# Values of a two-layer encoder step turned by VectorE and a pass through DRAM, instead of by TensorE

### What does this kernel compute?

```python
z = jnp.einsum('btd,de->bte', x, w_in)
qa, ka, va, qb, kb, vb, fz, ga, gb = jnp.split(z, SPLIT_AT, axis=-1)
logf = jax.nn.log_sigmoid((fz + b_f).astype(jnp.float32))   # 8 heads
...
s = jnp.einsum('bhqd,bshd->bhqs', q, k) * SCALE             # branch B; branch A has a window and sinks
s = s + Ft[..., past:, None] - Ft[..., None, :]             # Ft: running sum of logf
p = jax.nn.softmax(s, axis=-1)
o = jnp.einsum('bhqs,bshd->bqhd', p, v)                     # contracts over tokens
# values and logf are also outputs, row by token
```

### What does the change do?

The four-place wait and the three products of a weight tile stay as they are. Each value tile is now read from its PSUM bank by one VectorE instruction that turns every 32x32 block within itself (v_turned). SyncE's queue, in front of the weight loads of units 6 and 18 to 21, writes the tile with four transfers to a DRAM scratch (v_rows), which puts the blocks in their turned places, and in front of the loads of units 8 and 19 to 22 reads it back into kv. GpSimd zeroes the unused half of the last token block of kv. logf is stored straight from its eight rows, element by element, without a transpose. ScalarE's copies of the value tiles, TensorE's transposes of them, VectorE's copies to kv, and both steps of logft are gone. The keys are transposed as before.

```diff
+        v_blocks = [stage[:, 1, 0:TOK], conv[:, 0, 0:TOK], conv[:, 1, 0:TOK], a_ext[:, 0, 4:EXT], a_ext[:, 1, 4:EXT]]
+        v_rows = nc.dram_tensor("v_rows", (DEPTH, len(V_TILES), TOK, P), F32, kind="Internal").ap()
...
@@ -122,7 +122,7 @@
 TILE = {t: n for n, t in enumerate(TILES)}
-BY_SCALAR = ("ka", "va", "qa", "kb", "vb", "qb", "ga", "gb", "gate")
+BY_SCALAR = ("ka", "qa", "kb", "qb", "ga", "gb", "gate")
 COPIED = {t: n + 1 for n, t in enumerate([t for t in TILES if t[0] in BY_SCALAR])}
@@ -150,12 +150,8 @@
 at_unit(4, "rope", 2)
-at_unit(9, "logft", 0)
-at_unit(4, "kv", 1)
 at_unit(5, "rope", 3)
 at_unit(6, "rope", 4)
-for _t in range(4):
-    at_unit(14 + _t, "kv", 6 + _t)
 for _p in range(PAIRS):
@@ -199,6 +195,10 @@
 KV_TILES = [("ka", 0), ("va", 0)] + [("kb", t) for t in range(4)] + [("vb", t) for t in range(4)]
+V_TILES = [1, 6, 7, 8, 9]
+
+V_AWAY = {6: 0, 18: 1, 19: 2, 20: 3, 21: 4}
+V_BACK = {8: 0, 19: 1, 20: 2, 21: 3, 22: 4}
 LANDED_INPUTS = 12
@@ -435,6 +434,7 @@
             return {"pa": (a_gated, n(l, i + 1, KC)), "pb": (b_gated, n(l, i + 1, KC)),
+                    "va": (v_turned, n(l, 1, 5)), "vb": (v_turned, n(l, i + 2, 5)),
                     "wo": (r_ready, n(l, i + 1, 2 * KC)), "down": (r_ready, n(l, KC + i + 1, 2 * KC)),
@@ -524,6 +520,27 @@
+            def blocks_away(l, k):
+
+                sp.wait_ge(v_turned, n(l, k + 1, len(V_TILES)))
+                sp.sem_inc(gate_pass, 1)
+                for a in range(4):
+                    sp.dma_start(v_rows[l, k, :, 32 * a:32 * (a + 1)].rearrange("(b i) j -> i b j", i=32),
+                                 v_blocks[k][32 * a:32 * (a + 1), :].rearrange("i (b j) -> i b j", j=32))\
+                        .then_inc(v_away[k], 16)
+
+            def values_back(l, k):
+
+                cols = slice(V_TILES[k] * P, (V_TILES[k] + 1) * P)
+                sp.wait_ge(v_away[k], 64 * n(l, 1, 1))
+                sp.sem_inc(gate_pass, 1)
+                if k == 0:
+
+                    sp.wait_ge(masks_ready, 1)
+                    sp.sem_inc(gate_pass, 1)
+                sp.dma_start(kv[:, 0:2, cols], v_rows[l, k, 0:TP].rearrange("(t p) d -> p t d", p=P)).then_inc(v_back[k], 16)
+                sp.dma_start(kv[0:TS, 2, cols], v_rows[l, k, TP:TOK]).then_inc(v_back[k], 16)
+
             def cached_values(l):
@@ -537,6 +554,10 @@
                         cached_values(l)
+                    if u in V_AWAY:
+                        blocks_away(l, V_AWAY[u])
+                    if u in V_BACK:
+                        values_back(l, V_BACK[u])
                     if UNITS[u] is None or (l, u) == (0, 0):
@@ -600,10 +621,6 @@
-                passed(logf_turned, n(l, 1, 1))
-                pool.dma_start(p_logf[l, 0].rearrange("(t p) h -> p t h", p=P), logf_t[:, 0:2, :]).then_inc(logf_stored, 16)
-                pool.dma_start(s_logf[l, 0], logf_t[0:TS, 2, :]).then_inc(logf_stored, 16)
-
                 def store_kv(dst_p, dst_s, f0, nf, window_only):
@@ -636,6 +653,13 @@
+                passed(z_ready, n(l, 1, 1))
+
+                if l == 0:
+                    pool.wait_ge(masks_ready, 1)
+                for f in V_TILES:
+                    ins = nc.gpsimd.memset(kv[TS:P, 2, f * P:(f + 1) * P], 0.0)
+                ins.then_inc(v_zeroed, 1)
                 passed(f_ready, n(l, 1, 1))
@@ -648,7 +672,14 @@
-                passed(kv_turned, n(l, 5, 5))
+                passed(logf_ready, n(l, 1, 1))
+                pool.dma_start(p_logf[l, 0].rearrange("t h -> h t"), logf[:, 0:TP],
+                               allow_slow_non_contiguous=True).then_inc(logf_stored, 16)
+                pool.dma_start(s_logf[l, 0].rearrange("t h -> h t"), logf[:, TP:TOK],
+                               allow_slow_non_contiguous=True).then_inc(logf_stored, 16)
+
+                for k in range(len(V_TILES)):
+                    passed(v_back[k], 32 * n(l, 1, 1))
                 store_kv(p_swa_v, s_swa_v, 1, 1, True)
@@ -814,14 +845,6 @@
                     done(mm)
-                elif kind == "logft":
-                    pe.wait_ge(logf_ready, n(l, 1, 1))
-                    b = claim(l, ("logft", 0))
-                    settled()
-                    for t in range(3):
-                        w = P if t < 2 else TS
-                        mm = turned(b[0:w, t * NH:(t + 1) * NH], logf[:, t * P:t * P + w])
-                    done(mm)
                 elif kind == "keys":
@@ -992,7 +1015,8 @@
                 pe.wait_ge(vcache_in, 32 * n(l, 1, 1))
-                pe.wait_ge(kv_turned, n(l, values_count(6 + p - 4) if fox else 1, 5))
+                pe.wait_ge(v_zeroed, n(l, 1, 1))
+                pe.wait_ge(v_back[p - 3 if fox else 0], 32 * n(l, 1, 1))
                 pe.wait_ge(turned_act, n(l, 2 * p + 2, 2 * PAIRS))
@@ -1122,18 +1146,10 @@
                     sc.copy(kT[:, 1 + i, 0:TOK], b[:, 0:TOK]).then_inc(copied, 1)
-                elif kind in ("ka", "va", "vb"):
+                elif kind == "ka":
                     b = tile_wait(l, (kind, i))
-                    k = 0 if kind == "ka" else value_stage(1 if kind == "va" else 6 + i)
-                    if kind == "vb":
-
-
-                        back = ("kv", 6 + i - 2) if i >= 2 else ("kv", 1)
-                        act.wait_ge(spare_done, spare(l, back)[1])
-                        act.wait_ge(roped, n(l, 1, 5))
-                    if kind == "ka":
-                        swap(l, 0, b, 1.0)
-                    sc.copy(stage[:, k, 0:TOK], b[:, 0:TOK]).then_inc(copied, 1)
+                    swap(l, 0, b, 1.0)
+                    sc.copy(stage[:, 0, 0:TOK], b[:, 0:TOK]).then_inc(copied, 1)
                 elif kind in ("ga", "gb"):
@@ -1400,6 +1416,10 @@
                         merged_lo(l, i - 1)
+                elif kind in ("va", "vb"):
+                    k = 0 if kind == "va" else i + 1
+                    b = tile_wait(l, (kind, i))
+                    ve.transpose(v_blocks[k], b[:, 0:TOK]).then_inc(v_turned, 1)
                 elif kind == "wo" or (kind == "down" and c == 2):
@@ -1517,6 +1537,7 @@
                     dve.wait_ge(log_ready, n(l, 1, 1))
+                    dve.wait_ge(rows_free, n(l, 1, 1))
                     ve.scalar_tensor_tensor(logf[:], fz[:], 0.0, fe[:], ALU.min, ALU.subtract).then_inc(logf_ready, 1)
@@ -1532,13 +1553,6 @@
                     ve.tensor_copy(fsum[:, 0:P], fsum[:, P:2 * P]).then_inc(f_ready, 1)
-                elif kind == "logft":
-                    b, v = spare(l, ("logft", 0))
-                    dve.wait_ge(spare_done, v)
-
-                    dve.wait_ge(rows_free, n(l, 1, 1))
-                    ve.tensor_copy(logf_t[:, 0:2, :], b[:, 0:2 * NH].rearrange("p (t h) -> p t h", t=2))
-                    ve.tensor_copy(logf_t[0:TS, 2, :], b[0:TS, 2 * NH:3 * NH]).then_inc(logf_turned, 1)
                 elif kind == "rope":
@@ -1556,14 +1570,6 @@
                     ve.tensor_tensor(out, roped_a[:], roped_b[:], ALU.add).then_inc(roped, 1)
-                elif kind == "kv":
-                    b, v = spare(l, ("kv", i))
-                    dve.wait_ge(spare_done, v)
-                    if i == 1:
-
-                        dve.wait_ge(masks_ready, 1)
-                    ve.tensor_copy(kv[:, 0:3, i * P:(i + 1) * P],
-                                   b[:, 0:3 * P].rearrange("p (t c) -> p t c", t=3)).then_inc(kv_turned, 1)
                 elif kind == "scores":
                     dve.wait_ge(masks_ready, 1)
                     if i >= 2:
```

More of the change, by code:

```diff
@@ L346, in build @@
         f_rows = nc.dram_tensor("f_rows", (DEPTH, NH, NF), F32, kind="Internal").ap()
+        v_rows = nc.dram_tensor("v_rows", (DEPTH, len(V_TILES), TOK, P), F32, kind="Internal").ap()
+        v_turned, v_zeroed = sem("v_turned"), sem("v_zeroed")
+        v_away = [sem(f"v_away{k}") for k in range(len(V_TILES))]
+        v_back = [sem(f"v_back{k}") for k in range(len(V_TILES))]
         f_stored = sem("f_stored")
@@ L411, in rstd_bank @@
             return bank[(TILE[("gate", 1)] + 1) % 4 if i == 0 else 3]
-        def values_count(i):
-            return 1 if i == 1 else i - 4
         def released(l, key):
@@ L421, in released @@
                     "forget": (z_ready, n(l, 1, 1)),
-                    "logft": (logf_turned, n(l, 1, 1)),
-                    "kv": (keys_turned, n(l, KEY_TILES.index(i) + 1, 5)) if i in KEY_TILES
-                    else (kv_turned, n(l, values_count(i), 5)), "tails": (tails_turned, n(l, 1, 1)),
+                    "kv": (keys_turned, n(l, (KEY_TILES + [i]).index(i) + 1, 5)), "tails": (tails_turned, n(l, 1, 1)),
                     "s2": (masked, n(l, 5 * i + 1, 5 * PAIRS)), "s0": (masked, n(l, 5 * i + 3, 5 * PAIRS)),
@@ L469, in build @@
         block = ctx.enter_context(nc.Block())
-        def value_stage(i):
-            return 1 if i == 1 else i % 2
         def spare(l, key):
@@ L837, in step @@
                         pe.wait_ge(copied, n(l, COPIED[KV_TILES[i]], N_COPIED))
```

(2 more changed lines are left out.)

### What did one profiled run look like?

One profiled execution on the slowest core, in us unless ns is written; L12 is line 12 of the kernel. 1 busy time (PEld: TensorE's weight loads), 2 busy tenths in 40 slices (PEclk: granted clock), 3 DMA queues, 4 the chain that ended last, 5 costly groups with the idle time before them and its releaser, 6 DMA issues.

```text
span 925.7 us, 16871 instructions
## 1 busy us (share of the span) xinstructions
PE 911.1 (98%) x6506; PEld 883.5 (95%) x6506; DVE 600.2 (65%) x1281; ACT 507.5 (55%) x968; POOL 72.2 (8%) x113
## 2 busy tenths in 40 slices
PE   8999999999999999999999999999999999999996
PEld 7989999999999999999989899999999999999996
DVE  5787554678866666545588665548878666665554
ACT  5765554545855555533398655545486565554331
POOL 4004120000100000000000233100010000001000
PEclk9999999999999999999999999999999999999999
DMA  9656454653554554555734645456526554557621
GB/s 234 161 156 173 136 148 112 168 152 114 164 166 139 158 158 136 148 150 152 174 95 121 176 128 153 119 144 168 147 91 195 159 155 138 155 148 195 172 84 58
DMA packets 258101, 136.60 MB, mean 148 GB/s; under 512 B 23006, under 2 KB 254489, under 8 KB 258022
## 3 DMA queue, kind: packets, MB, share of 16 engines
q1 hardware_dynamic: 253717, 125.15, 48.7%
q0 software_dynamic: 4144, 10.11, 3.8%
q10 hardware_dynamic: 160, 0.26, 0.1%
HBM read 131.03 MB, written 4.60 MB: 147 GB/s over the span
## 4 chain that ended last, share of the span: by engine, by line
PE 97%; DVE 2%; ACT 1%; issue 0%; DVEq 0%
PE bank L723 29%; PE bank L725 28%; PE bank L724 28%; PE bank L783 3%; PE bank L1015 2%; PE bank L739 1%; PE bank L743 1%; PE bank L740 1%; PE bank L988 1%; PE bank L985 1%; PE bank L974 1%; PE bank L1023 0%; PE bank L957 0%; DVE w_lo L1379 0%; DVE raw L1698 0%
## 5 line engine op out<-in xcount | busy, mean ns | idle before, releaser
L723 PE MATMUL bank<-act_hi,w_hi 128*128 128x320 f32 x1296 | 404.7, 312 | 1.1 <-DVE w_lo L1379 1.1
L725 PE MATMUL bank<-act_hi,w_lo 128*128 128x320 f32 x1296 | 400.4, 309 | 0.0
L724 PE MATMUL bank<-act_lo,w_hi 128*128 128x320 f32 x1296 | 400.4, 309 | 0.0
L1379 DVE TENSOR_TENSOR w_lo<-raw,w_hi 128x1024 fp32r<-128x1024 f32 (+1 forms) x235 | 285.0, 1214 | 94.2 <-ACT w_hi L1102 92.9
L1102 ACT CAST w_hi<-raw 128x1024 fp32r<-128x1024 f32 (+1 forms) x235 | 242.5, 1033 | 153.8 <-PE bank L725 146.4
L723 PEld LDWEIGHTS bank<-act_hi,w_hi 128*128 128x128 f32 x1296 | 243.3, 188 | 8.3 <-issue 5.2
L724 PEld LDWEIGHTS bank<-act_lo,w_hi 128*128 128x128 f32 x1296 | 243.4, 188 | 0.0
L725 PEld LDWEIGHTS bank<-act_hi,w_lo 128*128 128x128 f32 x1296 | 243.3, 188 | 0.0
L723 PE MATMUL bank<-h_hi,w_hi 128*128 128x320 f32 x352 | 108.9, 309 | 0.0
L725 PE MATMUL bank<-h_hi,w_lo 128*128 128x320 f32 x352 | 108.8, 309 | 0.0
L724 PE MATMUL bank<-h_lo,w_hi 128*128 128x320 f32 x352 | 108.8, 309 | 0.0
(11 more groups left out here) (231 smaller groups left out, 1011.6 us busy)
## 6 DMA issues: line engine op xcount, KB each, us to landing
raw<-in_w_in SPq DMA_DIRECT2D x59, 512.0 KB, 3.8
raw<-in_w_gate SPq DMA_DIRECT2D x44, 512.0 KB, 3.7
raw<-in_w_up SPq DMA_DIRECT2D x44, 512.0 KB, 4.4
raw<-in_w_down SPq DMA_DIRECT2D x32, 448.0 KB, 3.8
raw<-in_w_o SPq DMA_DIRECT2D x16, 512.0 KB, 4.0
raw<-in_w_down SPq DMA_DIRECT2D x16, 512.0 KB, 3.9
raw<-in_w_in SPq DMA_DIRECT2D x18, 256.0 KB, 5.3
raw<-in_w_pa SPq DMA_DIRECT2D x32, 128.0 KB, 3.1
```

Source lines behind the costliest of these rows:

```text
L723: pe.matmul(out, wh, hi[:, k0 + c, :], start=begin and c == 0, stop=False)
L724: pe.matmul(out, wh, lo[:, k0 + c, :], start=False, stop=False)
L725: mm = pe.matmul(out, wl, hi[:, k0 + c, :], start=False, stop=end and c == n_chunks - 1)
L1379: ve.tensor_tensor(w_lo[:, slot, :, :].rearrange("p c e -> p (c e)")[:, 0:w], raw[:, slot, 0:w], hi.bitcast(F32), ALU.subtract).then_inc(l ...
```

### What were the times without the change?

| | before |
|---|---|
| time, median of 3 runs | 929.77 us (927.9 to 930.64) |
| the profiled execution | 927.49 us, span 925.7 us |
| PE busy | 911.1 us (98%) |
| DVE busy | 600.2 us (65%) |
| ACT busy | 507.5 us (55%) |
| POOL busy | 72.2 us (8%) |
| chain that ended last | PE 97%, DVE 2%, ACT 1% |
| granted TensorE clock | 0.999 |
| DMA | 136.60 MB, 148 GB/s on average |

### What was expected?

TensorE was taken as the bound: 3.2 us off for value-tile transposes and 1.0 for logf, 4.2 in all, with 0.3 allowed for small delays. The forecast was 925.9 us, range 923.5 to 929.3.

### Faster or slower?

The kernel needs nearly the same time, 0.41% more.

The changed kernel takes 932.05 us (median of 15 runs, 930.08 to 936.58) against 928.28 us before (15 runs, 927.31 to 930.68): a ratio of 1.0041, 95% interval 1.0032 to 1.005. It is slower by 3.8 us, where 925.9 us was forecast.

A forecast was written before the change was run, and what follows sets the result against it.

The forecast's parts named there:

- TensorE as the bound: Whole kernel: TensorE is busy for 98% of the span and carries 97% of the chain of waits, at full clock.
- the sum of what leaves it: On TensorE: value-tile transposes, 0.32 us a tile, 3.2 us in all, plus logf's turning, 1.0 us; 4.2 us off.
- The tightest is vb3 ... nothing stalls: At unit 22's load: vb3's write has about 7.9 us and takes up to 6; 0.3 us allowed for small delays.
- The window of vb3: From vb3's turning, done about 83.6 us, to ScalarE's split of unit 22 at 95.34; the write has about 7.9 us.
- The way to the other side: Units 21 to 24: 128-byte writes take 15 us or more, weights come late; about 934 us; slower had chance 0.13.

### Why was the prediction wrong?

**The main cause.** The changed kernel is slower because SyncE's in-order queue waits, ahead of the weight load of unit 6, until VectorE has turned the first value tile, and VectorE turns it only behind its list at the head of the layer. The wait is 32.8 us in the two layers; the loads of units 6 and 7 go late (33.80 us instead of 19.48 for unit 6 in layer 0), and TensorE stands for 5.97 us that it did not stand before. This is shown by moving that one tile's write from ahead of the load of unit 6 to ahead of that of unit 9, and its reading back from place 8 to 12 of the queue, with all transfers kept: TensorE's waits for w_lo fell from 7.1 to 1.1 us and the time from 932.05 us (932.92 on the same chip) to 923.73 us, which is 0.9961 of the kernel before (0.9945 to 0.9977). With the reading back alone moved, it stayed at 932.11 us.

**TensorE as the bound, and the sum of what leaves it: right.** The prediction had 0.32 us for each of ten value tiles, for the transposes that leave TensorE, and 0.5 us a layer for the forget logs, 4.2 us. With the wait out of the way the kernel is 927.92 - 923.73 = 4.2 us faster than before. By place, from the starts of the same products in the traces before and after the move, the logs gave 0.61 us a layer and a tile 0.32 to 0.36.

**The step that failed: "The tightest is vb3 ... nothing stalls".** Of the five waits a layer that the change puts into SyncE's queue, the prediction checked one, that of vb3, the last value tile of branch B; it called this one the tightest and allowed 0.3 us for all delays. TensorE stood for 5.97 us more, at the wait for va, which it had not checked. The window of vb3 held: its trip ended, and the load of unit 22 left at 92.94 us for a rounding at 98.85. The price of a wait in this queue was not set by its length but by what the loads behind it had in hand. The four tiles of branch B made SyncE wait for 22.8 us, and no product was late for it. At the head of a layer VectorE, ScalarE and TensorE have little in hand: in layer 0 of the kernel before, the remainder of unit 7 is started at 39.36 us and takes 1.22, and the products of that unit start at 41.52, a slack of 0.9 us, of which the transposes of va that are gone take 0.3. The load of unit 6 came late enough that ScalarE's rounding of unit 7 slipped by 3.1 us (42.21 - 36.01, less the 3.1 us by which this trace is late from its start), and a slip of 3.1 us against 0.6 us in hand leaves about 2.5; TensorE stood for 2.33.

**The way to the other side: the shape was right, the place and the cause were not.** The prediction feared late weights behind a slow write in 128-byte pieces at units 21 to 24. The weights were late, but at units 6 and 7, and behind a wait for VectorE. That its 934 us for this case lies near the measured 932.05 is luck, since the cause was another. The writes landed in a median of 1.7 to 3.7 us, and the wait for a landed write was 2.0 us of SyncE's time in all. The Trainium skill, on the page "VectorE: DVE Perf Modes", section "The three transpose paths", says that VectorE turns 32x32 blocks only, and warns that a DMA copy that transposes by strides can be 19 times slower than the DMA's own transposing path, where the innermost stride of its destination is large. The first is what this kernel does, in 0.51 us a tile. The second is not shown either way, since no run uses that path; the transfers here move whole runs of 32 elements and land in the times above.

**A cost that the prediction did not have: the clock.** From 6.0 us of stall less 4.2 of gain one would expect some 1.8 us, not 3.8 (5.0 on the chip of the later runs). Three traces have the wait: two of the changed kernel, and one with only the reading back of va moved. In two of them TensorE's granted clock fell to 0.50 as it stood ahead of unit 7 in layer 1 or as it started again, for several microseconds. The starts of the same products (the products with the values of the third head pair, and the first scores) show what that costs:

| start of the same product, us | before | changed, no fall | changed, again, fall | reading back moved, fall | trip moved |
|---|---|---|---|---|---|
| third values product, layer 0 | 88.52 | 92.01 | 89.34 | 88.74 | 86.64 |
| first scores, layer 1 | 500.16 | 507.49 | 506.33 | 507.07 | 497.99 |
| difference, less that of before | 0 | +3.84 | +5.35 | +6.69 | -0.29 |

So the stalls at the head of layer 1 cost 4.1 us against the kernel with the trip moved (3.84 + 0.29), without the fall, and 1.5 to 2.9 us more with it. In layer 0 the way from the first product of unit 1 to the third values product takes 71.78 us (20.23 to 92.01) in the changed kernel and 69.17 (17.47 to 86.64) with the trip moved, 2.6 us more. Together that is 6.7 us, somewhat more than the idle time, and less 4.2 of gain it leaves 2.5 without the fall and 4.0 to 5.4 with it. The fall came only in traces that have the wait; with the trip moved the granted clock stays at 1.00 there. How many runs had it can be read in part from the mean granted clock listed with each. It is 0.995 and 0.994 in the two traces with the fall, 0.997 in the one without, and 0.997 or more in all ten runs of the kernel before and all six with the trip moved. Of the 15 runs of the changed kernel eight have 0.995 or 0.996 (median 932.06 us) and seven 0.997 (median 931.39 us). So about half of them probably had the fall, and the kernel is slower than before without it too. The Trainium skill, on the page "TensorE: Matmul & The Clock Gate", section "What's actually happening", says that the array's clock follows how busy the engine has been. The two falls, each at a stall, agree; the third trace, with a stall of the same length and no fall, shows that the length alone did not decide it.

### What carries over to other kernels?

A wait placed in SyncE's in-order load queue delayed the loads behind it here (unit 6 from 19.48 to 33.80 us), so its price is read from the slack of those loads' users, place by place, and most of all at the head of a stage where the engines have the least in hand. Before trips through DRAM are hung into a weight queue, each place is to be compared with when its producer is really done in the trace, and moved behind loads that can go first: the same transfers, with the write of one tile three places later and its reading back four, made this change worth 4.2 us instead of a loss of 3.8. Whether turning that tile earlier in VectorE's list would do as well was not tried. In this kernel, 98% busy on TensorE, 5.97 us of new stalls there cost 6.7 us from start to start, and 1.5 to 2.9 us more where the clock fell with them.

### What did the runs show of the hardware?

- TensorE's clock fell at a stall of 2.5 us in the middle of the kernel (granted 0.50, products 0.27 us apart instead of 0.15) in two traces, and in a third, with a stall of 2.51 us at the same unit, it did not.
- At the start of the program the same eight products on the tile named idle took 1.44 us in five of six traces and 2.50 us in one, whose products stayed 0.27 us apart until 13.66 us and which was 3.1 us late by unit 1. The granted clock read 1.00 in all of them there, so that the pace, and not this reading, tells the late start.
- A 128x320 tile read from PSUM is turned in 32x32 blocks by VectorE in 0.51 us, and its four writes to DRAM, 40 KB each in pieces of 128 bytes, land in a median of 1.7 to 3.7 us beside the weight loads.
